# Attention without formed keys and values: plain float32 products with the key and value weights, and a reordered first half

## The edit

Keys and values are not formed any more. For each head, the own queries (64 columns, plain float32) are multiplied with the transposed key weights of that head, straight from the raw unit, without `w_hi` and `w_lo`; the result, 2048 features for each query, is rounded to `k_hi` and `k_lo` and multiplied with `u_hi` and `u_lo` of all tokens to give the scores of a pair of heads. After the softmax, the tokens come in once more (`xu`, 4 units, scaled by `rs1` while they are split) and are multiplied with the probabilities of all heads (`pu`); `pu` times the raw value weights, in plain float32, gives `yb` directly. The order of units and steps up to the last `ba` unit is now written out in `PLAN`, where `o` is the next unit for own rows, `k_out:1` a step and `xu0` a unit. Several buffers and banks move, and the features end with the last score product and the last `ga` or `gb` unit.

```diff
-PARTS = {"rg": 4, "iq": 4, "q": 4, "ga": 4, "gb": 4, "v": 4, "br": 2, "ba": 2, "wo": 4, "up": 4, "dn": 16}
+PARTS = {"rg": 4, "iq": 4, "q": 4, "ga": 4, "gb": 4, "xu": 4, "v": 4, "br": 2, "ba": 2, "wo": 4, "up": 4, "dn": 16}
 
 F_BANKS, T_BANKS, TURN_BANKS, MISC_BANKS = (0, 1), (3, 5), (4,), (2, 6, 7)
 
-OPEN_BANKS, MISC_BESIDE, TURN_BESIDE = (0, 1, 2, 6), (7,), (4, 7)
+OPEN_BANKS, PU_BANKS, TURN_BESIDE = (0, 1, 2, 6), (2, 6, 7), (4, 7)
+PU_RING = 8
+DIRECT = ("k", "v")
+K_BANKS = (0, 1, 2)
+SCORE_BANKS = (6, 7)
+PLAN = (
+    "ik0 o ik_out:0 rx0 o2 rx_out:0 rx1 rx_out:1 o split:0 o2 bd0 rx2 gates:0 gated:0 o lru_scan:0 o",
+    "rx_out:2 rx3 o lru_out:0 o rx_out:3 o split:1 o2 bd1 rx4 gated:1 gates:1 rx_out:4 lru_scan:1 o2 rx5",
+    "rx_out:5 o2 split:2 index:0 o index:1 o bd2 rx6 gates:2 gated:2 o lru_out:1 o index:2 lru_scan:2",
+    "rx_out:6 rx7 rx_out:7 index:3 index:4 o lru_out:2 split:3 o index:5 index:6 bd3 gates:3 gated:3",
+    "index:7 o lru_scan:3 o2 k0 k_out:0 o2 index_sum: o2 k_out:1 topk:0 k1 o topk:1 topk:2 o topk:3",
+    "topk:4 topk:5 o topk:6 scores:0 lru_out:3 topk:7 o2 k_out:2 o topk:8 k2 o2 k_out:3 topk:9 k3 topk:10",
+    "topk:11 o topk:12 o2 topk:13 scores:1 o topk:14 topk:15 o select: o k_out:4 bias:0 k4 o expo:0",
+    "norm:0 o k5 o bias:1 o4 expo:1 k_out:5 pt_out:0 norm:1 pt:0 o3 scores:2 pt_out:1 pt:1 o k_out:6 k6",
+    "bias:2 k7 expo:2 norm:2 k_out:7 o2 pt:2 scores:3 pt_out:2 o expo:3 bias:3 norm:3 o pt:3 pt_out:3 o2",
+    "xu0 o v1.0 xu1 o v0.0 v1.1 o v0.1 xu2 o xu3 v0.2 v0.3 yb_out:0 v1.2 yb_out:1 v1.3 ba0.0 ba0.1 ba1.0",
+    "ba2.0 ba3.0 ba1.1 ba2.1 ba3.1",
+)
...
+        if name == "o":
+            for _ in range(*numbers or [1]):
+                unit(*own.pop(0))
+        elif name == "xu":
+            unit("xu", 0, numbers[0])
+            do(*(("pu_out", 4 * numbers[0] + j) for j in range(4)))
+        else:
+            unit(name, *numbers)
...
+LAST_K = units_before("scores", HEADS // 2 - 1)
+LAST_U = max([LAST_K] + [n for n, (kind, _i, _part) in enumerate(UNITS) if kind in ("ga", "gb")])
+RAW_PLACES = (places(range(68, 116, 8)) + places([36], LAST_K) + places([44], LAST_K, LAST_UNIT["ba", 3])
+              + places([140], LAST_K) + places([0], LAST_U, LAST_UNIT["wo", 3])
+              + places([9], LAST_U, LAST_UNIT["up", 3]) + places([18], LAST_U, LAST_UNIT["up", 8])
+              + places([27], LAST_U, LAST_UNIT["up", 12]) + places([R + 14, R + 22], unit_at("xu", 0, 0))
+              + places([R + 42, R + 50], unit_at("xu", 0, 3)) + places([60], unit_at("v", 1, 3)))
+
+HI_PLACES = places(range(116, 140, 8)) + places([140], -1, LAST_K)
 LEAD_MANY, LEAD_FEW = 4, 3
-FEW_FROM = unit_at("v", 1, 0) + 1
-
-
-def place_units(spans):
+FEW_FROM = LAST_K
...
+            elif kind == "k":
+                for j in range(2):
+                    take("k", K_BANKS, ("k", i, j))
+            elif kind == "xu":
+                for f in range(4 * part, 4 * part + 4):
+                    take("pu", PU_BANKS, ("pu", f))
+            elif part == 0 and kind == "ba":
...
-    q_hi, q_lo = at("q_hi", R + 26, [P, HEADS, P], F32R), at("q_lo", R + 30, [P, HEADS, P], F32R)
-    k_hi, k_lo = at("k_hi", R + 18, [P, 2, S], F32R), at("k_lo", R + 22, [P, 2, S], F32R)
+    q = at("q", R + 1.5, [P, HEADS, OWN])
+    k_hi, k_lo = at("k_hi", R + 18, [P, KD, P], F32R), at("k_lo", R + 26, [P, KD, P], F32R)
     sig_a, sig_b = at("sig_a", R + 34, [P, KD, OWN]), at("sig_b", R + 38, [P, KD, OWN])
     pt = at("pt", R + 42, [P, HEADS // 2, 2, TT, P], F32R)
     pt_hi, pt_lo = pt[:, :, 0], pt[:, :, 1]
-    v_hi, v_lo = at("v_hi", R + 14, [P, TT, WIDE], F32R), at("v_lo", R + 22, [P, TT, WIDE], F32R)
+    pu = at("pu", 52, [P, PU_RING, WIDE])
...
-    mixed = at("mixed", 36, [P, KD, P], F32R)
-    u2 = at("u2", 44, [P, KD, P], F32R)
-    h = at("h", 52, [P, D])
-    g_fin = at("g_fin_sb", 36, [OWN, D])
+    mixed = at("mixed", 52, [P, KD, P], F32R)
+    u2 = at("u2", R + 34, [P, KD, P], F32R)
+    h = at("h", 44, [P, D])
+    g_fin = at("g_fin_sb", 52, [OWN, D])
     h_junk = at("h_junk", R + 8, [P, WIDE])
-    ctx = at("ctx", R + 12, [P, 4, HD])
...
+            if UNITS[n][0] == "xu":
+                for t in range(TT):
+                    c = slice(WIDE * t, WIDE * t + WIDE)
+                    ins = A.activation(w_hi[HI_PLACE[n][0]][:, c], raw[slot][:, c], ACT.Copy, scale=rs1[:, t:t + 1])
+                ins.then_inc(hi_ready, 1)
+                return
...
         def k_out(hd):
-            b, _use = PLACE["k", hd]
-            act.wait_ge(unit_done, LAST_UNIT["k", hd] + 1)
-            if hd < 2:
-
+            if hd % 2 == 0 and hd:
+                misc_ready(act, ("scores", hd // 2 - 1))
+            elif hd == 0:
                 misc_ready(act, ("index", KR - 1))
                 act.wait_ge(acc_done, KR)
                 act.wait_ge(lru_y, KR // 2)
-            else:
-                misc_ready(act, ("scores", hd // 2 - 1))
-            A.copy(k_hi[:, hd % 2], bank[b][:]).then_inc(k_rounded, 1)
+            act.wait_ge(unit_done, LAST_UNIT["k", hd] + 1)
+            e = slice(OWN * (hd % 2), OWN * (hd % 2) + OWN)
+            for j in range(2):
+                src = bank[PLACE["k", hd, j][0]][:].rearrange("p (f n) -> p f n", f=8)
+                A.copy(k_hi[:, 8 * j:8 * j + 8, e], src).then_inc(k_rounded, 1)
...
-        def v_out(g):
+            A.copy(pt_hi[:, p], bank[PLACE["pt", p][0]][:].rearrange("p (t n) -> p t n", t=TT)).then_inc(pt_rounded, 1)
+
+        def pu_out(f):
+            pu_ready(act, f)
+            if f >= PU_RING:
+                act.wait_ge(unit_done, max(unit_at("v", g, (f - PU_RING) // 4) for g in range(2)) + 1)
+            b = PLACE["pu", f][0]
+            A.activation(pu[:, f % PU_RING], bank[b][:], ACT.Copy, scale=par(PR_GMIX, f)).then_inc(drained[b], 1)
+
+        def yb_out(g):
             act.wait_ge(unit_done, LAST_UNIT["v", g] + 1)
-            misc_ready(act, ("pt", 3) if g == 0 else ("pv", 0))
-            for t in range(TT):
-                A.copy(v_hi[:, t], bank[PLACE["v", g, t][0]][:]).then_inc(v_rounded, 1)
-
-        def pv_out(g):
-            b, use = PLACE["pv", g]
-            misc_ready(act, ("pv", g))
-            if g:
-                misc_ready(act, ("turn_ctx", g - 1))
-            A.copy(ctx[:], bank[b][:].rearrange("p (j n) -> p j n", j=4)).then_inc(drained[b], 1)
-
-        def yb_out(g):
-            key = ("turn_ctx", g)
-            misc_ready(act, key)
-            A.copy(heads(yb, g)[:, :, :, 0:OWN], own_rows(bank[PLACE[key][0]])).then_inc(yb_rounded, 1)
+            A.copy(yb[:, 4 * g:4 * g + 4, 0:OWN], heads(g)).then_inc(yb_rounded, 1)
...
+            dve.wait_ge(hi_ready, SPLIT_RANK[n] + 1)
+            if UNITS[n][0] == "xu":
+                for t in range(TT):
+                    c = slice(WIDE * t, WIDE * t + WIDE)
+                    ins = V.scalar_tensor_tensor(out=w_lo[slot][:, c], in0=raw[slot][:, c], scalar=rs1[:, t:t + 1],
+                                                 in1=w_hi[HI_PLACE[n][0]][:, c].bitcast(F32), op0=ALU.mult,
+                                                 op1=ALU.subtract)
+                ins.then_inc(lo_ready, 1)
...
+        def direct(w, kind, i, part):
+
+            if kind == "k":
+                b, use = PLACE["turn", "q", i // 4]
+                pe.wait_ge(drained[b], use + 1)
+                for f in range(KD):
+                    if f % 8 == 0:
+                        dst = free(("k", i, f // 8))
+                    ins = T.matmul(dst[:, OWN * (f % 8):OWN * (f % 8) + OWN], w[:, P * f:P * f + P], q[:, i],
+                                   start=True, stop=True)
+            else:
+                dst = free(("v", i)) if part == 0 else bank[PLACE["v", i][0]]
+                for kk in range(4):
+                    k = 4 * part + kk
+                    b, use = PLACE["pu", k]
+                    pe.wait_ge(drained[b], use + 1)
+                    for j in range(4):
+                        hd = 4 * i + j
+                        ins = T.matmul(dst[:, OWN * j:OWN * j + OWN], w[:, WIDE * kk + P * j:WIDE * kk + P * j + P],
+                                       pu[:, k % PU_RING, OWN * hd:OWN * hd + OWN], start=k == 0 and j == 0, stop=k == KD - 1 and j == 3)
+            ins.then_inc(unit_done, 1)
+
         def unit(n, kind, i, part):
             if n == 0:
                 return
             w = width(n)
+            slot, use, _before = RAW_PLACE[n]
+            if kind in DIRECT:
+                pe.wait_ge(raw_in[slot], 16 * (use + 1))
+                direct(raw[slot], kind, i, part)
+                return
...
-            elif kind == "v":
-
-                banks = [free(("v", i, t)) if part == 0 else bank[PLACE["v", i, t][0]] for t in range(TT)]
-                wh, wl = (v.rearrange("p (k n) -> p k n", k=4) for v in (wh, wl))
-                for kk in range(4):
-                    k = 4 * part + kk
+            elif kind == "xu":
+
```

(105 more changed lines are left out.)

84 lines of the change are left out of this document (31 added, 53 removed).

## What the kernel has to compute

```python
S, D_MODEL, N_HEADS, HEAD_DIM = 512, 2048, 8, 128      # D_FF = 8192, top-k = 128
u = rms_norm(h, norm_mix_g)
proj = u @ w_in
(rx, rgate, q, k, v, iq, ik, iw, gate_a, gate_b) = split(proj)
ya = rg_lru(conv(rx), ...) * gelu(rgate)
# index scores from iq, ik, iw choose 128 keys for each query; then, for each head:
s = einsum('bqhd,bqkhd->bqhk', q, k_sel) * HEAD_DIM ** -0.5
p = softmax(where(valid, s - slopes * dist, -inf))
o = einsum('bqhk,bqkhd->bqhd', p, v_sel)               # yb
mixed = sigmoid(gate_a) * (ya @ w_branch_rnn) + sigmoid(gate_b) * (yb @ w_branch_attn)
h = h + mixed @ w_out
u = rms_norm(h, norm_mlp_g)
h = h + square(relu(u @ w_mlp_up)) @ w_mlp_down
return rms_norm(h, norm_final_g)
```

## Baseline

| | |
|---|---|
| time, median of 3 runs | 953.96 us (952.24 to 956.16) |
| profiled execution, its own time | 951.06 us |
| its span, the slowest core | 948.8 us (cores 937.0 to 948.8) |
| TensorE busy | 810.8 us (85%) |
| VectorE busy | 695.1 us (73%) |
| ScalarE busy | 611.3 us (64%) |
| moved | 261.48 MB, mean 276 GB/s |
| chain that ended last | TensorE 48%, DMA 32%, VectorE 10%, ScalarE 8% |

### Its profile

One profiled execution on the slowest core, in us unless ns is written; L12 is line 12 of the kernel. 1 busy time (PEld: TensorE's weight loads), 2 busy tenths in 40 slices (PEclk: granted clock), 3 DMA queues, 4 the chain that ended last, 5 costly groups with the idle time before them and its releaser, 6 DMA issues.

```text
span 948.5 us, 9180 instructions; the slowest of 8 cores (937.0 to 948.8 us)
## 1 busy us (share of the span) xinstructions
PE 810.8 (85%) x3532; PEld 630.4 (66%) x3532; DVE 695.1 (73%) x524; ACT 611.3 (64%) x543; POOL 3.9 (0%) x8
## 2 busy tenths in 40 slices
PE   2899999999999999999988968897777767767765
PEld 1778887878888888888876646765555544444443
DVE  4856769679799764455387978896777777777775
ACT  5737777886455544544285868995777666666664
POOL 0000000000000000000000000000000000000000
PEclk9999989999999999999998999998999999999999
DMA  8567476565777765869999999999999999999992
GB/s 268 195 204 256 143 221 189 190 222 195 231 250 227 241 243 189 258 223 320 334 330 341 299 339 343 339 322 320 342 340 341 323 343 343 337 330 339 342 346 69
DMA packets 37306, 261.48 MB, mean 276 GB/s; under 512 B 4176, under 2 KB 4432, under 8 KB 5840
## 3 DMA queue, kind: packets, MB, share of 16 engines
q1 hardware_dynamic: 36976, 260.38, 83.0%
q10 hardware_dynamic: 288, 0.52, 0.2%
HBM read 260.36 MB, written 0.52 MB: 275 GB/s over the span
## 4 chain that ended last, share of the span: by engine, by line
PE 48%; DMA 32%; DVE 10%; ACT 8%; issue 2%; SPq 0%; ACTq 0%; DVEq 0%
DMA raw<-w_dn 21%; PE bank L1059 10%; PE bank L1061 10%; PE bank L1060 10%; DVE w_lo L749 9%; PE bank L1151 8%; DMA raw<-w_up 7%; PE bank L1152 7%; ACT w_hi L503 6%; DMA raw<-w_ik 2%; PE bank L1169 1%; DMA raw<-w_iq 1%; DMA raw<-w_q 1%; PE bank L1065 1%; SPq L453 0%
## 5 line engine op out<-in xcount | busy, mean ns | idle before, releaser
L749 DVE TENSOR_TENSOR w_lo<-raw,w_hi 128x2048 fp32r<-128x2048 f32 x245 | 550.1, 2256 | 191.1 <-ACT w_hi L503 189.6
L503 ACT CAST w_hi<-raw 128x2048 fp32r<-128x2048 f32 x245 | 458.3, 1879 | 206.0 <-DMA raw<-w_dn 67.6
L1151 PE MATMUL bank<-w_hi,hid 128*128 128x512 f32 x256 | 107.3, 419 | 57.1 <-DVE w_lo L749 57.1
L1151 PE MATMUL bank<-w_hi,u 128*128 128x512 f32 x256 | 112.4, 439 | 33.6 <-DVE w_lo L749 32.9
L1151 PEld LDWEIGHTS bank<-w_hi,hid 128*128 128x128 f32 x256 | 48.0, 187 | 93.4 <-DVE w_lo L749 84.9
L1059 PE MATMUL bank<-u_with_own,w_hi 128*128 128x512 f32 x272 | 108.0, 397 | 1.2 <-DVE w_lo L749 1.0
L1061 PE MATMUL bank<-u_with_own,w_lo 128*128 128x512 f32 x272 | 106.4, 391 | 0.0
L1060 PE MATMUL bank<-u_lo,w_hi 128*128 128x512 f32 x272 | 106.3, 391 | 0.0
L1152 PE MATMUL bank<-w_lo,u 128*128 128x512 f32 x256 | 105.6, 413 | 0.0
L1152 PE MATMUL bank<-w_lo,hid 128*128 128x512 f32 x256 | 100.6, 393 | 0.0
L1151 PE MATMUL bank<-w_hi,u_with_own 128*128 128x512 f32 (+1 forms) x240 | 93.9, 393 | 0.0
(11 more groups left out here) (186 smaller groups left out, 823.0 us busy)
## 6 DMA issues: line engine op xcount, KB each, us to landing
raw<-w_up SPq DMA_DIRECT2D x64, 1024.0 KB, 32.2
raw<-w_dn SPq DMA_DIRECT2D x63, 1024.0 KB, 33.5
raw<-w_ga SPq DMA_DIRECT2D x16, 1024.0 KB, 8.7
raw<-w_gb SPq DMA_DIRECT2D x16, 1024.0 KB, 8.4
raw<-w_wo SPq DMA_DIRECT2D x16, 1024.0 KB, 18.0
raw<-w_rx SPq DMA_DIRECT2D x8, 1024.0 KB, 8.6
raw<-w_rg SPq DMA_DIRECT2D x8, 1024.0 KB, 7.9
raw<-w_iq SPq DMA_DIRECT2D x8, 1024.0 KB, 9.5
```

What stands on the lines that cost most here:

```text
L503: A.copy(w_hi[HI_PLACE[n][0]][:, 0:width(n)], raw[slot][:, 0:width(n)]).then_inc(hi_ready, 1)
L749: V.tensor_tensor(w_lo[slot][:, 0:w], raw[slot][:, 0:w], w_hi[HI_PLACE[n][0]][:, 0:w].bitcast(F32), ALU.subtract).then_inc(lo_ready, 1)
L1151: T.matmul(dst[:, 0:cols], a[:, k], wh[:, kk], start=k == 0, stop=False)
```

## Expected

TensorE was taken to bound the kernel to the last score product at 340 us, then transfers: 532 us more, to 872 against 930 before. 953.96 - 58 = 896 us, some 5 us off for earlier saturation: 892, range 868 to 925.

## Timing with the edit

The edit saved 4.0% of the run time.

| | before | after |
|---|---|---|
| median | 953.1 us (950.89 to 956.16) | 915.3 us (913.55 to 917.94) |
| ratio | | 0.9604, 95% interval 0.9567 to 0.964 |
| span, slowest core | 948.8 us | 913.4 us |
| TensorE busy | 810.8 us | 770.0 us |
| VectorE busy | 695.1 us | 668.7 us |

The change makes the kernel 38 us faster, to 915.3 us. The forecast was 892 us, with a range of 868 to 925, from the 953.96 us known for the kernel before: 62 us faster.

A forecast was written before the change was run, and what follows sets the result against it.

The forecast's parts named there:

- TensorE is the limit up to the release of the features, the transfers behind it: Whole kernel: TensorE limits until the features' memory takes weights (427 us before); then transfers at 332 GB/s set the end.
- The bytes moved by the last score product: 89 MB: Up to the last score product: 80 weight blocks and the tokens, 89 of 265.7 MB, moved; 176.7 MB left, 532 us.
- The last score product at 340 us, by 1,412 matmuls at 0.221 us and 4 us of stalls: Before the features are freed: 24 + 1,412 x 0.221 = 336 us, plus 4 us of VectorE stalls, gives 340 us.
- A plain product with 64 columns costs no more than 0.221 us: TensorE's new plain products: 0.27 us occupied against 0.39 to 0.40 for 512 columns, so 0.221 us bounds all from above.
- Key blocks that need less TensorE time than their transfer win 5 us more: Key stage: transfers may be nearly saturated earlier, giving some 5 us more, from 896 to 892 us.
- The chain key, top-k and softmax might not overlap: First key block to last score: 115 us of VectorE work unoverlapped, saturation from 455 us, about 1,007 us; chance of slower 0.04.

## Afterwards

### Why the prediction was right in direction and too high in its gain

The forecast was 892 us, 62 us faster; 915.3 us were measured, 38 us faster and within the stated range of 868 to 925.

**The cause of the gain.** The transfers of weights set the end of both kernels: from 427 to 930 us before, and from 370 to 895 us after, they run at 332 GB/s with a DMA share of 0.99. So the time follows from how much transfer time is lost ahead of that, that is, how long the queue took beyond what its bytes need at 332 GB/s. By 560 us the kernel before had moved 137.1 MB, which leaves 560 - 137.1 / 0.332 = 147 us lost; the kernel after had moved 153.8 MB and lost 97 us. That is 50 us less, and the tokens' second pass adds 4.2 MB, or 12.6 us. The difference, 38 us, is near the measured gain (953.1 to 915.3 us by the medians, 948.8 to 913.4 us by the profiled spans). By stage, the loss shrank by 7 us up to 200 us, by 26 us from 200 to 350 us (233 to 290 GB/s), and by 18 us from 350 to 450 us.

**What shrank it.** Two things in one: less TensorE work per megabyte in the key stage (a key unit holds TensorE for 16 x 0.223 = 3.6 us instead of 48 x 0.227 = 10.9 us), and features (the normalized tokens, whose memory takes weights later) that end with the last score product at 361 us, and no more with value units, the last of which was asked for at 425 us and multiplied until 473 us. Neither of the two is enough. With the whole computation changed but the units and steps in the order of before, the kernel took 966.4 us, ratio 1.010 to the kernel before; with the key half alone in that order 993.6 us, ratio 1.037; with the value half alone in that order 938.7 us, ratio 0.995; and with the value half alone in the new order 964.8 us, ratio 1.012. Each ratio is to the kernel before on the same chip. The gain of 4% needs the short key units and an order that fits them, together. The new order with nothing else changed, and the key half alone in the new order, were not run; the last of these ratios speaks against a gain from the order alone.

**Step by step.**

- *TensorE is the limit up to the release of the features, the transfers behind it.* Right in the main. But behind the release, from 380 to 450 us, TensorE is busy 70 of 70 us on every core of the kernel after, with the DMA share at 0.99: both are full there.
- *The bytes moved by the last score product: 89 MB.* Right: the windows give 6.8 + 38.2 + 44.2 = 89.2 MB at 361.5 us.
- *The last score product at 340 us, by 1,412 matmuls at 0.221 us and 4 us of stalls.* This is the step that failed; it came at 361.5 us. In the 337.5 us behind the first 24, TensorE was busy 322 us instead of 312, and it stood still for 15.6 us instead of 4. The saturated stretch then ended at 895 us instead of 872, and that is the miss. The count was right: the trace has 1,598 records there, in which 128 key products and 54 others stand twice, so 1,416 products. The price was not: 0.221 us was the mean of records in the kernel before, of which 54 were second halves too; a product with 512 columns follows the last one by 0.227 us, and 1,412 of those are 320 us. The waits were the larger part. 7.2 us of them are for the rest `w_lo` of the weights, 3.3 us for results that ScalarE takes from the banks, 1.3 us for `k_lo`, and 3.0 us, which the kernel before has too, stand at the start. From 206 to 361.5 us TensorE was busy 94%, VectorE 81%, and the DMA share was 0.88, where the kernel before from 200 to 350 us had TensorE at 99.7%, VectorE at 82% and the DMA share at 0.74. The transfers are a small part of this at most: with three quarters of the key weights' transfer left out, 6.3 MB, the last scores started 2.4 us earlier on average of the cores, and three of four executions took 904.8 to 907.9 us, beside 906.9 and 907.4 us in two of four with the full transfer on the same chip.
- *A plain product with 64 columns costs no more than 0.221 us.* Right in size, and by luck: 32 products take 7.15 us in the chain, 0.223 us each. The 0.27 us that it was taken from was the duration of half a product: the trace shows each plain float32 product as two records, with a weight load of 0.19 us each. The page "FP8 and Floating Point Precision" of the Trainium skill, section "TensorE Precision Notes", gives four passes for a true float32 product. Four passes of 64 columns at 2.4 GHz would be 0.107 us, an estimate from that page; the measured 0.223 us decides here.
- *Key blocks that need less TensorE time than their transfer win 5 us more.* The transfers did come near to saturation in the key stage, with a share of 0.88, but no gain beyond the count is seen: by the last score product 89.2 MB had moved, the 89 counted without it, and it came 21 us later than forecast. (The forecast's own sum, 896 less 5, is 891 and not 892.)
- *The chain key, top-k and softmax might not overlap.* It was given 1,007 us, and a slower kernel the chance of 0.04. In the kernel after it cost little, 1.3 us of waits for `k_lo`, because of the order, which could be read in the diff. But its mechanism is real: in the order of before, with the whole new computation, TensorE waits up to 9.2 us at a time for the rest `k_lo` of VectorE and 8.0 us for banks that still hold gates; from 200 to 350 us it is busy 118 of 150 us, at a mean granted clock of 0.85. The new order puts `k_out` and the score products further from their key unit. With only the key stage put back into the old rhythm, the rest of the new order kept, the kernel took 926.1 us beside 912.6 us for the change on the same chip (907 us in the faster two of its four executions): 13 to 19 of the some 50 us between the old order and the new (966.4 and 915.3 us), and its last score product came 19 us later. The rest of what the order is worth lies in its first stage and in having 12 more own-row units done ahead of the last score; these two were not taken apart.

**The clock adds to long waits.** In the kernel with the whole new computation in the old order, TensorE stood still for 8 us. Behind that its granted clock was 0.50, the lower of the two levels, 1.2 GHz: 16 plain products took 7.06 us instead of 3.6, and float32r products of 0.39 us took 0.63 us for another 4 us. In the kernel with the key half alone the mean granted clock was 0.82 over 150 us, where the kernel before had 1.00. The page "TensorE: Matmul & The Clock Gate" of the Trainium skill, section "HAM oscillation — how this bites in real kernels", warns of this: gaps in which TensorE idles throw it back to the cold clock. The trace agrees, with its 8 us gap and the clock of 0.50 behind it. With waits of at most 1.5 us in its key stage but for one of 2.5 us, the kernel after kept a mean granted clock of 0.98 from 206 to 361.5 us.

**What stays open.** With 3.15 MB of the tokens' second pass left out, the time was 920.8 us, ratio 0.9623, no less than the change, 0.9604, and behind the last score product a core took 550.1 us on average, beside 549.2 us in the change. So the 12.6 us of that pass in the account are not 12.6 us that could be had back: from 380 to 450 us TensorE has no idle time either. How much of the stretch behind the release TensorE holds, and how much the transfers, was not taken further.

### What to carry to other kernels

Where transfers set the end, add up the transfer time that is lost until they are saturated (the moment, minus the bytes moved by then at the saturated rate); an earlier saturation with fewer bytes moved can be worth little, as the value half showed with a saturation 77 us earlier for 5 us of time. When a unit of work becomes three times shorter on one engine, look at the order around it: here the latency of the other engines, which its length had hidden, turned into waits, and the long ones were paid for again at a lower clock. A forecast by the work of the busiest engine needs a term for its waits: here they were 15.6 of 337.5 us, 5%, and not 1%. The share of the second engine alone does not tell it: VectorE was at 82% in the kernel before, where TensorE hardly waited. Take the price of a product from the distance between two, and see whether one stands as one record or as two.

### What was not expected of the hardware

- A plain float32 product of a 128x128 weight with 64 columns costs as much TensorE time, 0.223 us, as a float32r product with 512 columns, 0.227 us from one to the next, and stands in the trace as two records.
- The kernel before differed between chips: 953.1, 956.6 and 943.9 us. The ratio of the change was 0.9604 on one and 0.9693 on another, where its two faster executions are at 0.961; so ratios were compared, and times only within a chip.
